# VectorE's order around the first and last Strassen pairs of two layers, and the place of the sample scores

### What is the reference?

```python
def mla_project(h, pos, w_in, q_norm, w_qb, kv_norm):
    z = h @ w_in
    cq = rmsnorm(z[..., :Q_LORA], q_norm)
    ckv = rmsnorm(z[..., Q_LORA:Q_LORA + KV_LORA], kv_norm)
    ...
def swa_project(h, w_in):
    z = h @ w_in
    q, k, v, gate = ...
def swa_sample_attention(q, k, v, buf_k, buf_v, sinks, past_len):
    kk = jnp.concatenate([buf_k, k], axis=1)
    vv = jnp.concatenate([buf_v, v], axis=1)
    sc = jnp.einsum('btkgd,bskd->bkgts', q, kk).astype(jnp.float32) * SWA_SCALE
    ...
for i in range(DEPTH):
    ap, a_s = rmsnorm(hp, pre_norm[i]), rmsnorm(hs, pre_norm[i])
    ...                                   # mla_* for i = 0, swa_* for i = 1
    hp = hp + rmsnorm(mp, post_norm[i])
    hs = hs + rmsnorm(ms, post_norm[i])
```

### What does the change do?

Layer 1: the first standard tile is scaled ahead of `t_add(2)`; in the first pair, ScalarE's `product_high(5)` moves behind the copy of p1, and VectorE's `t_low(4)` moves from ahead of the join into it, while the sums of weights for the next pair move behind the sums that free banks. In the later pairs only sum 4 moves. Layer 2: `t_low(3)` moves behind the last scaling ahead of the pairs, and in the last pair `key_low(0)` moves behind the join. TensorE runs `job(4)` one quarter further ahead of the scores, and ScalarE waits for the keys' state alone, on a semaphore of its own.

```diff
@@ -555,7 +555,7 @@
         std_gate(1)
         for n in range(1, 5):
             t_high(n)
-        product_high(3), product_high(4), product_high(5)
+        product_high(3), product_high(4)
         for p in range(N_PAIRS):
             for i in range(N_PROD):
                 if i == 0:
@@ -563,6 +563,8 @@
                     if p:
                         act.wait_ge(joined, join_no(p - 1, "u2"))
                     nc.scalar.activation(in_two(p1[:]), product_psum(N_PROD * p), ACT.Copy).then_inc(p1_kept, 1)
+                if p == 0 and i == 0:
+                    product_high(5)
                 product_high(N_PROD * p + i + 6)
                 if i == 0 and p:
                     act.wait_ge(joined, join_no(p - 1, "c21_scaled"))
@@ -682,19 +684,24 @@
             dve.wait_ge(p1_kept, p + 1)
             stored(0)
             add(c11, p1[:], "p2")
+            if p == 0:
+                t_low(4)
             made("c11")
             scaled(c11, early)
-            weight_sums(p + 1, (1, 2, 4))
+            if p:
+                weight_sums(p + 1, (1, 2))
             done("p6")
             stored(1)
             add(u2[:], p1[:], "p6")
             made("u2")
             add(c22, u2[:], "p5")
+            if p == 0:
+                weight_sums(1, (1, 2))
             made("u4")
             add(c12, c22, "p3")
             made("c12")
             scaled(c12, late)
-            weight_sums(p + 1, (3,))
+            weight_sums(p + 1, (4, 3))
             done("p7")
             add(c22, c22, "p7")
             made("c22")
@@ -753,17 +760,18 @@
         dve.wait_ge(consts_in, 16)
         nc.vector.tensor_tensor(diag, g.ident[:].unsqueeze(1).to_broadcast([P, NT + 1, P]),
                                 stat[:, 1, :].unsqueeze(2).to_broadcast([P, NT + 1, P]), ALU.mult).then_inc(spaced, 1)
+        dve.wait_ge(s_made, 3)
+        scale(0)
         t_add(2)
-        dve.wait_ge(s_made, 3)
-        scale(0), scale(1)
+        scale(1)
         weight_sums(0, (1, 2))
         t_add(3), t_add(4)
         t_low(1)
         weight_sums(0, (4,))
         scale(2)
-        t_low(2), t_low(3)
+        t_low(2)
         weight_sums(0, (3,))
-        t_low(4)
+        t_low(3)
         for p in range(N_PAIRS):
             join(p)
         dve.wait_ge(consts_in, 48)
@@ -2269,7 +2277,7 @@
     p1_kept, joined = late_sem("f_p1_kept"), late_sem("f_joined")
     q_out = [sem(f"f_q_out{u}") for u in range(2)]
     gate_out = [sem(f"f_gate_out{u}") for u in range(2)]
-    tail_out = sem("f_tail_out")
+    tail_out, kst_in = sem("f_tail_out"), sem("f_kst_in")
     first_f = 2 * N_OUT
     STD = (0, 1, 2, 3, 6, 7)
     n_tiles = first_f + len(STD) + 2
@@ -2467,7 +2475,7 @@
         load(first_f + 4)
         load(first_f + 5)
         sp.wait_ge(p_done, N_PROD * last_pair + ORDER.index("p4") + 1)
-        nc.sync.dma_start(g.kst[:], a["state_kT"]).then_inc(g.state_in, 16)
+        nc.sync.dma_start(g.kst[:], a["state_kT"]).then_inc(kst_in, 16)
         nc.sync.dma_start(g.vs[:], a["state_v"]).then_inc(g.state_in, 16)
         nc.sync.dma_start(g.sinks[:], a["sinks"]).then_inc(sinks_in, 16)
         sp.wait_ge(joined, len(JOINS) * len(PAIRS))
@@ -2681,7 +2689,7 @@
         act.wait_ge(joined, join_no(last_pair, "c22_scaled"))
         key_tail(1)
         act.wait_ge(k_kept, 4)
-        act.wait_ge(g.state_in, 32)
+        act.wait_ge(kst_in, 16)
         for j in range(2):
             nc.scalar.activation(g.kst[:, :, j, P - 1:P].rearrange("p b o -> p (b o)"), g.k_tail[:, j, P:P + DEC],
                                  ACT.Copy).then_inc(k_kept, 1)
@@ -2906,6 +2914,8 @@
                                                op1=ALU.subtract).then_inc(q_lo, 1)
 
         def key_low(j):
+            if j:
+                dve.wait_ge(k_lo, 4 * j)
             for ab in range(2):
                 r, other = slice(ab * 64, ab * 64 + 64), slice(64 - ab * 64, 128 - ab * 64)
                 dve.wait_ge(k_hi, 2 * j + ab + 1)
@@ -2970,7 +2980,8 @@
             weight_sums(p + 1, (3,))
             done("p4")
             add(c21, u2[:], "p4")
-            result_low(PAIRS[p][0])
+            if p < last_pair:
+                result_low(PAIRS[p][0])
             done("p7")
             add(c22, c22, "p7")
             made_here("c22")
@@ -2987,11 +2998,13 @@
         t_low(2)
         scale(2)
         weight_sums(0, (1, 2))
-        t_low(1), t_low(4), t_low(3)
+        t_low(1), t_low(4)
         scale(3)
         weight_sums(0, (4, 3))
+        t_low(3)
         for p in range(len(PAIRS)):
             join(p)
+        result_low(PAIRS[last_pair][0])
         result_low(PAIRS[last_pair][1])
         dve.wait_ge(sinks_in, 16)
         nc.vector.tensor_scalar(g.nsinks[:], g.sinks[:], -1.0, None, ALU.mult).then_inc(negated, 1)
@@ -3145,9 +3158,11 @@
         for q in range(n_products):
             product(q)
         queries_kept(pe)
+        job(4, range(0, 2))
         for part_no in range(4):
             own = range(2 * part_no, 2 * part_no + 2)
-            job(4, own)
+            if part_no < 3:
+                job(4, range(2 * part_no + 2, 2 * part_no + 4))
             if part_no == 0:
                 pe.wait_ge(joined, join_no(last_pair, "u3"))
                 pe.wait_ge(k_kept, 6)
@@ -3873,7 +3888,7 @@
         pe.wait_ge(p_copied, 1)
 
     def mix(pe, own):
-        pe.wait_ge(g.state_in, 48)
+        pe.wait_ge(g.state_in, 32)
         for b in own:
             for gp in range(2):
                 c = b * H + gp * 8
```

### What did one profiled run look like?

How to read it: one execution, slowest core, us unless ns; L and a number is a source line. 1 busy time by engine, 2 the same in 40 slices (tenths; PEclk the granted TensorE clock), 3 DMA queues, 4 the chain that set the end, 5 groups by cost and what they waited for, 6 DMA issues and landing times.

```text
span 1559.6 us, 28930 instructions
## 1 busy us (share of the span) xinstructions
PE 1527.4 (98%) x10940; PEld 1433.9 (92%) x10940; DVE 969.9 (62%) x1804; ACT 661.4 (42%) x1410; POOL 630.5 (40%) x697
## 2 busy tenths in 40 slices
PE   8999999999999999999999999999999998999998
PEld 8999999999999999999998668999999998977897
DVE  7966456776776767675766564003587897189414
ACT  7533223444444444444444443012264343389421
POOL 2644324233433333333332533550224555089622
PEclk9999999999999999999999999999999999999999
DMA  4233312111111111111125977669822335354233
GB/s 178 96 108 105 118 57 82 45 47 50 48 42 55 45 46 57 45 48 41 48 69 181 337 278 255 210 210 326 299 106 105 139 139 199 123 147 133 84 136 123
DMA packets 107980, 193.34 MB, mean 124 GB/s; under 512 B 10450, under 2 KB 70499, under 8 KB 107555
## 3 DMA queue, kind: packets, MB, share of 16 engines
q1 hardware_dynamic: 96260, 153.98, 29.5%
q10 hardware_dynamic: 6208, 21.26, 3.6%
q0 software_dynamic: 5376, 16.26, 2.8%
HBM read 137.36 MB, written 56.18 MB: 124 GB/s over the span
## 4 chain that ended last, share of the span: by engine, by line
PE 89%; DVE 4%; ACT 1%; issue 1%; DMA 1%; POOL 1%; SPq 0%; DVEq 0%; ACTq 0%
PE ps L3011 11%; PE ps L1375 9%; PE ps L3126 7%; PE ps L1445 7%; PE ps L892 7%; PE ps L809 6%; PE ps L3275 4%; PE ps L1427 4%; PE ps L1388 3%; PE ps L1381 3%; PE ps L1410 2%; PE ps L1411 2%; PE ps L1412 2%; PE ps L1413 2%; PE ps L1414 2%; PE ps L129 2%
## 5 line engine op out<-in xcount | busy, mean ns | idle before, releaser
L1070 POOL TENSOR_SCALAR b_prob<-b_prob,b_share 128x896 f32<-128x896 f32 (+7 forms) x128 | 97.3, 763 | 299.3 <-DVE b_share L1290 298.2
L1166 ACT ACTIVATE b_pth<-ps 128x512 fp32r<-128x512 f32 (+1 forms) x160 | 86.2, 555 | 88.9 <-PE ps L1427 80.4
L1158 ACT ACTIVATE b_prob<-ps,b_least 128x896 f32<-128x896 f32 (+7 forms) x128 | 95.0, 744 | 58.1 <-DVE b_least L1282 57.8
L1282 DVE CUSTOM_DVE_ANT_0 ps<-ps,b_mask 128x896 f32<-128x896 f32 (+7 forms) x128 | 97.4, 761 | 29.4 <-PE ps L1414 27.8
L1295 DVE TENSOR_TENSOR b_ptl<-ps,b_pth 128x512 fp32r<-128x512 f32 (+1 forms) x160 | 99.1, 632 | 20.7 <-ACT b_pth L1166 19.8
L1375 PE MATMUL ps<-cqh,b_w_hi 128*128 128x344 f32 x300 | 97.2, 324 | 0.3 <-DVE b_ql L1220 0.3
L1375 PE MATMUL ps<-cql,b_w_hi 128*128 128x344 f32 x300 | 96.2, 321 | 0.0
L1375 PE MATMUL ps<-cqh,b_w_lo 128*128 128x344 f32 x300 | 95.9, 320 | 0.0
L1445 PE MATMUL ps<-b_pth,b_vh 128*128 128x256 f32 x320 | 91.4, 286 | 2.0 <-DVE b_ov L1306 1.8
L1445 PE MATMUL ps<-b_pth,b_vl 128*128 128x256 f32 x320 | 89.6, 280 | 0.0
L1445 PE MATMUL ps<-b_ptl,b_vh 128*128 128x256 f32 x320 | 89.4, 279 | 0.0
(11 more groups left out here) (465 smaller groups left out, 5044.7 us busy)
## 6 DMA issues: line engine op xcount, KB each, us to landing
w_raw_d<-in_w_tiles SPq DMA_DIRECT2D x26, 512.0 KB, 4.3
c_pages<-in_cache_pages SPq DMA_DIRECT2D x80, 160.0 KB, 3.7
gate_scratch<-a_stage ACTq DMA_DIRECT2D x16, 512.0 KB, 2.6
o_scratch<-b_ov POOLq DMA_DIRECT2D x64, 128.0 KB, 2.6
q_scratch<-f_qst ACTq DMA_DIRECT2D x16, 512.0 KB, 3.5
s_q<-q_scratch SPq DMA_DIRECT2D x32, 256.0 KB, 4.1
b_gate<-gate_scratch SPq DMA_DIRECT2D x60, 128.0 KB, 2.7
c_pages<-in_cache_pages POOLq DMA_DIRECT2D x48, 160.0 KB, 4.2
```

Source lines behind the costliest of these rows:

```text
L1070: nc.gpsimd.tensor_scalar(prob[:, n % 4, 0:keys], prob[:, n % 4, 0:keys], share[:, n % 4:n % 4 + 1], 1.0, ALU.mult, ALU.mult).then_inc(nor ...
L1282: nc.vector.tensor_tensor_reduce(scores_of(n, t), scores_of(n, t), mask_of(t), 1.0, FAR, ALU.add, ALU.min, least[:, n % 4:n % 4 + 1]).then ...
```

### How fast was the old version?

| what | us |
|---|---|
| median of 3 runs | 1564.21 (1563.59 to 1564.97) |
| the profiled execution's own time | 1561.36 |
| its span in the profile | 1559.6 |
| PE busy | 1527.4 (98%) |
| DVE busy | 969.9 (62%) |
| ACT busy | 661.4 (42%) |
| POOL busy | 630.5 (40%) |

### Did it help?

The changed kernel takes 1548.78 us (median of 4 runs, 1546.95 to 1549.16) against 1563.9 us for the kernel before (4 runs, 1561.17 to 1564.97). The profiled execution took 1546.95 us, with a span of 1544.8 us against 1559.6.

The account below looks back on a forecast made before the run. The prediction took TensorE, busy for 98% of the span, to bound the kernel; removed waits of 4.9 + 1.8 + 2.8 = 9.5 us, less some 0.3 us, gave 1555.0 us, range 1552.0 to 1558.5 us.

Parts of the forecast that it names:

- the sum itself: Whole kernel: the change is worth the TensorE idle time it removes, 9.5 us less some 0.3 us.
- The wait before the scores: Last pair of layer 2: the join ends about 5 us earlier, so the whole 4.9 us wait goes.
- Layer 2's start: Layer 2's second product: one `t_low` moved behind the gate scaling that frees p6's bank removes 1.8 of 1.9 us.
- Layer 1: First pair and first standard tile after the norm: 2.8 of 4.8 us of waits are gained.
- its new waits: Layer 1's first pair: changed VectorE order and TensorE's earlier arrival bring new waits of 2 us.
- The forecast wait of the next pair's p1 for c12: Layer 1: two weight sums now stand ahead of c12, which p1 waits for; part of the 2 us of new waits.
- The rival way: Layer 1's VectorE queue stalls TensorE 8 us or more, tail's gain lost: about 1566 us; chances 0.08 within 0.2%, 0.03 slower.
- The carry to the end: Whole kernel: some 0.3 us of the 9.5 us gained is not carried to the end.

Follow-up runs that it names:

- layer 2's end alone: The kernel before with only the change's hunks of layer 2's last pair: 1555.02 us against 1564.11, ratio 0.9949.
- layer 1 alone: The kernel before with only the change's hunks of layer 1: 1558.17 us against 1564.11, ratio 0.9968.

### Why the prediction named the right waits and was too small

The forecast was 1555.0 us, between 1552.0 and 1558.5; the time is 1548.78. The step that failed is the sum itself: "its worth is the idle time of TensorE that it removes". The removed idle time was counted, and nothing for the matmuls behind it, which ran at half clock and cost 4.0 us more than after the change.

**The main cause of the 15.1 us.** Some 10 us are waits of TensorE that VectorE's order had caused, and some 4 to 5 us are matmuls that ran at half clock behind the two longest of them. In the trace before, TensorE stood still for 3.1 us in layer 1's first pair and then, within a microsecond, ran at 1.2 GHz for 3.3 us; it stood still for 4.9 us before the samples' scores and then ran at 1.2 GHz for 6.3 us. In the trace of the changed kernel both places run at 2.4 GHz. Matmul by matmul the two half-clock stretches cost 1.35 and 2.69 us, 4.0 us together; the waits gave 11.4 us, of which 1.2 were lost again on the way. With the wait before the scores of the kernel before filled by 30 useless matmuls and nothing else changed, the kernel got 2.4 us faster, although it did more and the operands that end the wait came no earlier: that gain is the clock's alone. In layer 1 no such fill was run; there the clock's share is read from the matched traces.

The mean granted clock of the executions agrees. It was 0.994 to 0.997 in 24 executions of the kernel before and 0.997 to 1.000 in 4 of the changed kernel; from the means 0.9955 and 0.9988 the clock's share is, as an estimate, 0.32% of 1560 us, some 5 us. Among the 24 the time goes with it: on average 1565.4 us at 0.994, 1564.0 at 0.995, 1562.9 at 0.996 and 1561.7 at 0.997. The traced execution of before, at 0.997, was one of the cheapest, so the usual one lost somewhat more to the clock than its trace shows.

The hint was in the trace. In the timeline of before, 16 score matmuls behind the 4.9 us wait took 1.87 us and the next 16 took 1.06. The Trainium skill states the rule on the page "TensorE: Matmul & The Clock Gate", in the section "What's actually happening": the array's clock is halved when the engine has been idle and set free again by activity. The traces agree, with 0.50 behind the two waits and 1.00 where they are gone.

**The wait before the scores: right.** It was to give 4.9 us by moving `key_low(0)` behind the last join; matmul by matmul the change gave 5.2 there. Putting `key_low(0)` back alone made the changed kernel 3.6 us slower (1552.36 us) and brought a wait of 2.1 us back, with another for the load of the samples' queries up from 0.5 to 2.1 us. The part of a gate tile put ahead of the scores (the forecast says half a tile more; it is a quarter more, half in all) was counted as part of it, and isn't: with TensorE's order put back the kernel took 1548.25 us, the same.

**Layer 2's start: right, a little small.** Forecast 1.8 us, measured 2.3 in the matched traces, with no run of its own: the scaling that frees p6's bank stands behind two `t_low` instead of three, and the wait of 1.9 us is gone.

**Layer 1: right in kind, its new waits too large.** 2.8 us were to remain of 4.8, after new waits of 2 us from VectorE's longer queue. There was one, of 1.0 us, ahead of p4, which in both traces starts 0.10 us behind the end of c22's first sum, as the forecast had it. The forecast wait of the next pair's p1 for c12 did not come: the two weight sums ahead of c12 took 1.67 and 0.69 us, and c12 was done at 69.3 us, as p4 ended. Waits gave 4.0 us there, 1.2 more than forecast, and the layer's part alone made the kernel of before 5.9 us faster, with the clock. Its several moves were not run one by one. The rival way, in which VectorE's longer queue stalls TensorE by 8 us or more and the load of the state eats the tail's gain, did not come: no wait for that load stands in the list.

**The carry to the end: too small.** 0.3 us were to be lost; by the start of layer 2 1.2 us were. TensorE reached the samples' attention about 4 us earlier and waited 2.2 us for cache pages, which before had no wait in the list.

**What the range missed.** The time is 6.2 us below the forecast. Between the forecast gain and the 14.9 us of the matched traces lie 5.7 us: 4.0 of clock, 1.2 of layer 1's waits, 0.5 of layer 2's start, 0.3 of the scores' wait and 0.6 behind it, less 0.9 of carry.

### What carries over to other kernels?

Price a wait of TensorE with the stretch behind it: read the granted clock of the microseconds after each long wait, since a busy engine at half clock shows in no list of waits; here two such stretches added 4.0 us to some 10 us of waits. In an engine that works its list in order, put last what the next engine does not need yet: moving four operations of 1.2 to 2.3 us behind a join carried the change at layer 2's end, which alone was worth 9.1 of the 15.1 us, with no instruction removed. Test a clock's share by filling the wait with useless work and leaving the wait itself.

### What did the runs show of the hardware that was not expected?

Not every wait of the same length has the same price, nor every stretch at half clock. The unchanged 1.9 us wait at layer 2's start was followed by full clock in the trace of before and by 3.4 us at 0.50 in the kernel with the filled wait. The unchanged 3.1 us wait of layer 1 was followed by some 3.3 us at 0.50 in the trace of before; in the kernel with layer 2's end alone the granted clock was 0.62 over 69 to 72 us, 0.50 over 72 to 76 us and 0.93 over 76 to 80 us, which is some 6.8 us at half clock. The unchanged 4.9 us wait went with 6.8 us at 0.50 in the trace of before, and in the kernel with layer 1 alone with some 10 us (0.53 over 1303 to 1308 us, 0.50 over 1308 to 1313 and 0.96 over 1313 to 1320). The 2.1 us wait that came back with `key_low` had full clock behind it. Two close kin of the changed kernel, with the scores' order or `key_low` put back, have some 3.4 us at 0.50 where layer 2's norm begins (0.60 and 0.66 on average over 1150 to 1154 us), where the changed kernel's own trace has full clock behind the same wait of 0.7 us. These stretches cost 0.5 to 0.6 us each, matmul by matmul, against 1.35 us for the one in layer 1: a wait of 0.8 us, which stands a little later in the changed kernel's own trace, is gone in theirs, so part of the slower matmuls fell into it. The same section of the Trainium skill's page "TensorE: Matmul & The Clock Gate" says that what drives the gate runs freely and does not start anew with a kernel, which would make the price change from execution to execution; the traces agree so far as the prices differ, and no run here shows that this is why.

The same instructions of VectorE differ much in length: `key_low`'s eight took 1.2 to 3.3 us each in the changed kernel, and a scaling of 516 columns 0.69 to 2.27 us in the trace before. The traces show what goes with it. Here is one long scaling, the GpSimd operation that was running as it started, and a short scaling:

```profile
1297.42 2.40 POOL L2498 TENSOR_TENSOR w_lo_d<-w_raw_d,w_hi_d 128x1024 fp32r<-128x1024 f32 x1
1298.10 2.27 DVE L2935 TENSOR_TENSOR f_stage<-f_stage,f_spread 128x516 f32<-128x516 f32 x1
1309.38 0.69 DVE L2935 TENSOR_TENSOR f_stage<-f_stage,f_spread 128x516 f32<-128x516 f32 x1
```

Both traces, before and after, hold 112 such scalings of the pairs and `key_low` operations. The 51 that started while a GpSimd operation was running took their shortest time (0.70 or 1.22 us) plus what was left of that operation, less 0.12 to 0.15 us; the other 61 took the shortest time to within 0.02 us. The 84 sums of the trace before that read a product in PSUM took 0.68 to 0.69 us either way. So in these traces the length of such an operation goes with where it falls beside GpSimd's list. No run here moves GpSimd's work alone, so that it is the cause is not shown.
